# Building one-hot tiles on VectorE: three wide operations per set of eight tokens, or sixteen narrow ones

## The chip, the cores and the metric

The kernel runs on one core of one Trainium2 chip. The metric is device time in microseconds (us). One core has five engines that run their own instruction streams and meet at semaphores: TensorE (PE, matmuls), VectorE (DVE), ScalarE (ACT), GpSimd (POOL) and SyncE (SP, which here only issues DMAs).

## The reference

One inference step of a two-layer decoder: layer 0 is an mLSTM mixer, layer 1 a sliding-window attention, and each is followed by a PEER channel mixer. 256 prompt tokens and 8 sample tokens go through it together, 264 in all. What matters here is PEER: each token chooses 128 of 16,384 experts (eight heads, sixteen experts each), named by a pair of keys (i, j) of 128 each, and gets a gate for each.

```python
idx = top_i[:, :, 0, :, None] * N_KEYS + top_i[:, :, 1, None, :]   # i * 128 + j, then the best 16 per head
gate = jax.nn.softmax(best_s, axis=-1)
a = jax.nn.gelu(jnp.einsum('td,ted->te', xb, jnp.take(u, ib, axis=0)))
out = jnp.einsum('te,ted->td', a * gb, jnp.take(v, ib, axis=0))
```

## The kernel before, in words

The kernel does not gather experts. It computes gelu(x·u) for all 16,384 experts, as 128 "units" of 128 experts each (index i or row `i` of `w3`), multiplies the result by a dense gate array that is zero where a token did not choose the expert, and multiplies by all of v. Each weight unit (128x1024, float32) is split into a high and a low part of reduced width, and each product is done as three matmuls.

The stream of the units of u is a pipeline of four engines. SP loads a unit into a ring of four. ACT casts each half of it (128x512) to `split` (line 859, `high`). POOL subtracts to get the low half (line 1608, `lows`), reading two operands in SBUF and writing one. PE runs 24 matmuls of 264 columns on each half (line 387, `x_tile`); ACT then evacuates the unit with Gelu (line 919). There are four half buffers, so POOL's next subtraction can only start when PE has released a half and ACT has cast it.

The dense gate array is built in the last half of that stream, in sets of eight tokens, 33 sets for each of the two layers (`SETS`). For set n:

- VectorE builds, for each of the eight tokens, two 128x128 one-hot tiles in `hot` (in the `scb` area). The partition is the token's choice (128 of them), the column is the key. `of_j` has a 1 where the column equals j, `of_i` has the gate where the column equals i. `turned` holds i, j and gate with one column per token. This is `one_hots`, lines 1300, 1301 and 1304. `hot` has two sets.
- PE multiplies them (`gate_set`, 16 matmul instructions of 128 columns, into `pb`), then runs two units of u.
- VectorE multiplies the result, read from PSUM, into `w3` (`apply`, line 1311), then multiplies two rows of `w3` with the Gelu of the two units that PE ran after the gate set (`take_row`, line 1318, both inputs in SBUF).

The order on VectorE is, for set n: one-hots of set n+1, `apply(n)`, two rows. It is a loop of 15 passes, two sets each, for each layer; three sets stand ahead of the loop or behind it. PE's order is: wait for `hot` of set n, gate set n, unit, unit. So the one-hots of set n+1 must be ready when PE has run the two units of set n, or PE waits.

Of the kernel before, what the change touches and what calls it, by code (L numbers as in the profile page):

```python
# [24 lines left out]
ALU = mybir.AluOpType  # L25
# [3 lines left out]
P = 128  # L29
# [18 lines left out]
NK = 128  # L48
# [82 lines left out]
def _build(nc, io, ctx):  # L131
# [5 lines left out]
    def sem(name):  # L137
        if name not in sems:
            sems[name] = ctx.enter_context(nc.semaphore(name))
        return sems[name]  # L140
# [35 lines left out]
    def cst(name, rows=P):  # L176
        a, n = CONSTS[name]
        return const[0:rows, a:a + n]
# [4 lines left out]
    ident, iota, ones = cst("ident"), cst("iota"), cst("ones")  # L183
# [34 lines left out]
    turned = top[:, 0:3 * T].rearrange("p (k t) -> p k t", k=3)  # L218
# [98 lines left out]
    hot = scb.rearrange("p (s k t n) -> p s k t n", s=2, k=2, t=8)  # L317
# [840 lines left out]
    def _(dve):  # L1158
        V = nc.vector
# [109 lines left out]
        def peer(L):  # L1269
# [8 lines left out]
            for a, (t0, n) in enumerate(TILES):  # L1278
                last = V.tensor_reduce(gsum[0:n, a, :], best_s[0:n, a], AX.X, ALU.add)
            link(last)  # L1280
            for a, (t0, n) in enumerate(TILES):
                last = V.reciprocal(gsum[0:n, a, :], gsum[0:n, a, :])
            link(last)
            for a, (t0, n) in enumerate(TILES):
                last = V.tensor_tensor(best_s[0:n, a], best_s[0:n, a], gsum[0:n, a, :].rearrange(
                    "p (h o) -> p h o", o=1).to_broadcast([n, PH, TOPK]), ALU.mult)
# [1 line left out]
            dve.wait_ge(sem("choice_turned"), L + 1)  # L1288
            V.tensor_copy(turned[:, :, :], pb[:, 0:3, 0:T]).then_inc(sem("choice_kept"), 1)
            dve.wait_ge(sem("choice_kept"), L + 1)  # L1290
            every_key = iota.rearrange("p (o n) -> p o n", o=1).to_broadcast([P, 8, NK])

            def per_token(row, it, s):

                return row[:, bass.ds(it * 16 + 8 * s, 8)].rearrange("p (t o) -> p t o", o=1).to_broadcast([P, 8, NK])

            def one_hots(it, s):

                of_i, of_j = hot[:, s % 2, 0], hot[:, s % 2, 1]
                V.tensor_tensor(of_i, every_key, per_token(turned[:, 0], it, s), ALU.is_equal)  # L1300
                V.tensor_tensor(of_j, every_key, per_token(turned[:, 1], it, s), ALU.is_equal).then_inc(  # L1301
                    sem("hot_plain"), 1)
                dve.wait_ge(sem("hot_plain"), it * 2 + (n0 + s + 1))
                V.tensor_tensor(of_i, of_i, per_token(turned[:, 2], it, s), ALU.mult).then_inc(sem("hot"), 1)  # L1304

            def apply(it, s):

# [12 lines left out]
            n0 = SETS * L  # L1320
            n_r = (NK - SPREAD_AT) * L
            dve.wait_ge(sem("ones_written"), EXP_AT * (L + 1))
            one_hots(0, 0)
            one_hots(0, 1)
            for s in range(2):
                dve.wait_ge(evacuated, peer_groups[L] - NK + SPREAD_AT + 2 * s)
                if s:
                    dve.wait_ge(sem("row_gated"), n_r + 2)
                apply(0, s)
                if s == 0:  # L1330
                    one_hots(0, 2)
                for k in range(2):
                    take_row(0, SPREAD_AT + 2 * s + k, n0 + s + 1)
# [53 lines left out]
        r = lambda i, a=0, b=T: R[:, i, a:b]  # L1387
# [58 lines left out]
        for h in range(HA):  # L1446
# [20 lines left out]
            for a in range(4):  # L1467
                last = V.tensor_tensor(qn[:, :, a, 0:NSM], q[:, :, TP:T], n_new[:, h], ALU.mult)
# [8 lines left out]
            for s in range(2):  # L1477
                last = V.tensor_scalar(wk[:, s, :], pb[:, s, :], gcol[:, 8 + HA * s + h:9 + HA * s + h], None, ALU.mult)
# [22 lines left out]
        link(V.tensor_tensor(res, res, sq, ALU.add))  # L1501
        norm(0, U_OUT + DC)
        peer(0)
        norm(1)

# [10 lines left out]
        for half in range(2):  # L1516
            rr = slice(half * HD, (half + 1) * HD)
            base = qbd[rr, 0, 0, 2 * half:2 * half + 1]
            for G in range(2):
                dst = bass.AP(base.tensor, base.offset + G * (P + 8),  # L1520
                              [[pitch, HD], [4, 2], [1, 2], [2 * P + 16, NSM]])
                last = V.tensor_copy(dst, qb[rr, 4 * G:4 * G + 4, TP:T].rearrange("p (a c) b -> p a c b", c=2))
# [45 lines left out]
        for i in range(8):  # L1568
# [14 lines left out]
            if i == 3:  # L1583
                dve.wait_ge(sem("att_s_out"), 1)
                for half in range(2):
                    rr = slice(half * HD, (half + 1) * HD)
                    src = pb[rr, 1, 256:256 + NSM * 16].rearrange("p (b a h c) -> p a c b h", b=NSM, h=2, c=2)
                    last = V.tensor_copy(ot[rr, :, TP:T].rearrange("p (a c) b -> p a c b", c=2),
                                         src[:, :, :, :, half])
                last.then_inc(sem("att_s_done"), 1)  # L1590
        att_keep(6)
        att_keep(7)
        norm(2, U_BO)
        peer(1)
        norm(3)

# [236 lines left out]
```

## Time and profile before

| | |
|---|---|
| median of three runs | 2559.77 us (2559.47 to 2562.77) |
| profiled execution | 2562.77 us, its span 2561.0 us |
| PE, matmuls | 91% busy |
| VectorE | 67% busy |
| ScalarE | 44% busy |
| GpSimd | 42% busy |
| loop over the sets, layer 0 | about 805 to 1062 us of the span |
| loop over the sets, layer 1 | about 1904 to 2162 us of the span |

The median is what a change is compared with; the profile shows one execution, and an engine's busy time there includes time in which an instruction of its own was started but held up. How busy an engine is over the whole span says little here, since the stages have different limits: the loop over the sets is read by itself.

### The profile page before, as it was taken

To read this page: it belongs to the slowest core of one execution; us is meant where nothing else is said; L and a number is where in the kernel's file an instruction comes from. 1 tells how busy PE (TensorE), PEld (TensorE's weight loads), DVE (VectorE), ACT (ScalarE), POOL (GpSimd) and SP (SyncE) were. 2 spreads that over 40 slices of the span, in tenths; PEclk is the share of its full clock that TensorE was granted. 3 is DMA by queue.
4 is the path that set the end of the run, shared out by engine and by line. 5 is a ranking of instruction groups with operands and counts; after the bars stand their busy time and mean duration, and the time that the engine had idled before them with its cause. 6 is when DMAs were issued, how large, how long until landed. Compare 5 with 4: busy or idle time off the path is not lost.

```text
span 2561.0 us, 50876 instructions
## 1 busy us (share of the span) xinstructions
PE 2330.9 (91%) x17330; PEld 2150.4 (84%) x17330; DVE 1714.8 (67%) x3066; ACT 1136.4 (44%) x2231; POOL 1076.8 (42%) x754
## 2 busy tenths in 40 slices
PE   7889999999949889899999888999589888999998
PEld 6855445799949889899999776999589888999997
DVE  6414444339998999755555644199979998555555
ACT  5523333256633333355555543466343333555554
POOL 5711110279948888300000230799588885000000
PEclk9999999999979999999999989999889999999999
DMA  4487886445524333355555532445333333555553
GB/s 160 136 230 295 328 321 253 150 149 172 172 83 139 123 123 123 123 180 180 180 180 180 181 112 99 147 161 178 107 120 123 118 124 114 180 180 180 180 180 107
DMA packets 105490, 420.80 MB, mean 164 GB/s; under 512 B 12101, under 2 KB 12701, under 8 KB 95945
## 3 DMA queue, kind: packets, MB, share of 16 engines
q1 hardware_dynamic: 92728, 335.28, 39.1%
q0 software_dynamic: 12400, 83.47, 9.4%
q8 instruction: 45, 0.74, 0.1%
q10 hardware_dynamic: 288, 1.08, 0.1%
q14 instruction: 29, 0.24, 0.0%
HBM read 375.14 MB, written 44.63 MB: 164 GB/s over the span
## 4 chain that ended last, share of the span: by engine, by line
PE 63%; issue 13%; POOL 12%; DVE 10%; ACT 1%; DMA 1%; DVEq 0%; POOLq 0%; ACTq 0%; SPq 0%
PE pa L387 39%; PE pb L387 24%; POOL split L1608 12%; DVE scb L1301 3%; DVE scb L1304 2%; DVE big L1318 2%; DVE scb L1300 1%; DMA raw<-in_units 1%; ACT top L919 0%; DVE big L1437 0%; ACT big L887 0%; DVE big L1539 0%; POOLq L1607 0%; DVE big L1535 0%; DVE big L1311 0%
## 5 line engine op out<-in xcount | busy, mean ns | idle before, releaser
L859 ACT CAST split<-raw 128x512 fp32r<-128x512 f32 x1176 | 720.9, 619 | 1005.9 <-PE pa L387 726.5
L1608 POOL TENSOR_TENSOR split<-raw,split 128x512 fp32r<-128x512 f32 x664 | 1027.9, 1572 | 291.1 <-ACT split L859 281.4
L387 PE MATMUL pa<-xh,split 128*128 128x264 f32 x5280 | 1005.9, 289 | 117.0 <-POOL split L1608 93.1
L387 PEld LDWEIGHTS pa<-xh,split 128*128 128x128 f32 x5280 | 840.2, 191 | 126.8 <-POOL split L1608 85.4
L387 PE MATMUL pa<-xl,split 128*128 128x264 f32 x2640 | 756.8, 287 | 0.0
L1207 DVE TENSOR_TENSOR split<-raw,split 128x512 fp32r<-128x512 f32 x512 | 354.2, 692 | 304.7 <-ACT split L859 304.7
L387 PEld LDWEIGHTS pa<-xl,split 128*128 128x128 f32 x2640 | 507.1, 192 | 0.0
L387 PE MATMUL pa<-wsplit,split 128*128 128x264 f32 x3072 | 417.8, 285 | 6.6 <-DVE wsplit L1355 6.6
L387 PE MATMUL pb<-wsplit,split 128*128 128x264 f32 x3072 | 416.1, 284 | 0.0
L387 PEld LDWEIGHTS pa<-wsplit,split 128*128 128x128 f32 x3072 | 393.3, 189 | 6.9 <-issue 6.9
L387 PEld LDWEIGHTS pb<-wsplit,split 128*128 128x128 f32 x3072 | 391.9, 189 | 0.0
L387 PE MATMUL pb<-scb 128*128 128x128 f32 (+2 forms) x1080 | 139.3, 282 | 49.1 <-DVE scb L1304 49.1
L387 PEld LDWEIGHTS pb<-scb 128*128 128x128 f32 (+1 forms) x1080 | 129.1, 194 | 56.2 <-DVE scb L1304 55.0
L1657 POOL DMA_DIRECT2D big<-in_kw_in x1 | 1.2, 1192 | 389.4 <-DVE big L1180 389.4
L1318 DVE TENSOR_TENSOR big<-big,top 128x264 f32 (+1 forms) x128 | 140.1, 1129 | 19.3 <-ACT top L919 11.5
L387 PE MATMUL pa<-big,raw 128*128 128x264 f32 x640 | 150.4, 390 | 2.5 <-ACT big L1046 1.7
L387 PEld LDWEIGHTS pa<-big,raw 128*128 128x128 f32 x640 | 119.6, 190 | 37.0 <-issue 16.6
L1304 DVE TENSOR_TENSOR scb<-scb,top 128x1024 f32<-128x1024 f32 x66 | 134.9, 2043 | 8.8
L1215 DVE MAX8 top<-scb 128x8 f32<-128x128 f32 (+1 forms) x192 | 47.1, 321 | 104.2 <-ACT scb L924 103.8
L1301 DVE TENSOR_TENSOR scb<-const,top 128x1024 f32<-128x1024 f32 x66 | 115.2, 1745 | 0.0
L1355 DVE TENSOR_TENSOR wsplit<-big,wsplit 128x264 fp32r<-128x264 f32 x256 | 109.3, 427 | 1.1 <-ACT wsplit L968 1.1
L968 ACT CAST wsplit<-big 128x264 fp32r (+1 forms) x256 | 104.6, 409 | 6.0 <-DVE big L1311 6.0
(241 smaller groups left out, 1841.6 us busy)
## 6 DMA issues: line engine op xcount, KB each, us to landing
raw<-in_units SPq DMA_DIRECT2D x636, 512.0 KB, 3.3
big<-in_state_in POOLq DMA_DIRECT2D x20, 1024.0 KB, 8.3
out_state_out<-big POOLq DMA_DIRECT2D x20, 1024.0 KB, 5.3
halves<-in_state_in POOLq DMA_DIRECT2D x12, 1024.0 KB, 9.1
out_state_out<-halves POOLq DMA_DIRECT2D x12, 1024.0 KB, 5.3
out_c_prompt<-big POOLq DMA_DIRECT2D x4, 1024.0 KB, 5.1
bias_rows<-scb POOLq DMA_DIRECT2D x1, 3072.0 KB, 39.0
big<-in_skeys POOLq DMA_DIRECT2D x2, 1024.0 KB, 7.5
```

The source lines that it names most:

```text
L387: return pe.matmul(out, lhs, rhs, start=start, stop=stop)
L859: nc.scalar.copy(split[:, 2 * (n % 2) + half, 0, :], ring[:, slot, half * 512:(half + 1) * 512]).then_inc(high_done, 1)
L968: nc.scalar.copy(wsplit[:, i % 4, 0, :], big[:, bass.ds(it * (4 * T) + i * T, T)] if it is not None else w3[:, i, :]).then_inc(sem("w_high ...
L1207: V.tensor_tensor(split[:, 2 * (n % 2) + half, 1, :], ring[:, slot, o], split_f[:, 2 * (n % 2) + half, 0, :], ALU.subtract).then_inc(low_d ...
L1215: last = V.max(s[:, o], v)
L1300: V.tensor_tensor(of_i, every_key, per_token(turned[:, 0], it, s), ALU.is_equal)
L1301: V.tensor_tensor(of_j, every_key, per_token(turned[:, 1], it, s), ALU.is_equal).then_inc(sem("hot_plain"), 1)
L1304: V.tensor_tensor(of_i, of_i, per_token(turned[:, 2], it, s), ALU.mult).then_inc(sem("hot"), 1)
L1318: V.tensor_tensor(w, w, gelu[:, i % RING, :], ALU.mult).then_inc(sem("row_gated"), 1)
L1355: V.tensor_tensor(wsplit[:, i % 4, 1, :], big[:, bass.ds(it * (4 * T) + i * T, T)], wsplit_f[:, i % 4, 0, :], ALU.subtract).then_inc(sem(" ...
L1608: nc.gpsimd.tensor_tensor(split[:, v, 1, :], ring[:, (a + k) % RING, o], split_f[:, v, 0, :], ALU.subtract).then_inc(low_done["pool"], 1)
L1657: pool.dma_start(kw[:, :, :, 0:WINDOW - 1], io["kw_in"]).then_inc(sem("kw_in"), 16)
```

## The change

`one_hots` is written anew. The three operations on 128x1024 (compare with i, compare with j, multiply by the gate), with a semaphore between the second and the third, become sixteen operations on 128x128. For each token one `tensor_scalar` compares the row of keys with the token's j, and another compares it with the token's i and multiplies by the gate in the same instruction. The values of the token are operands of one column (one value per partition, here called pointer scalars): one for the first kind, two for the second. The result is the same, `hot` has the same layout, and only the last of the sixteen signals PE.

```diff
-            every_key = iota.rearrange("p (o n) -> p o n", o=1).to_broadcast([P, 8, NK])
-
-            def per_token(row, it, s):
-
-                return row[:, bass.ds(it * 16 + 8 * s, 8)].rearrange("p (t o) -> p t o", o=1).to_broadcast([P, 8, NK])
 
             def one_hots(it, s):
 
-                of_i, of_j = hot[:, s % 2, 0], hot[:, s % 2, 1]
-                V.tensor_tensor(of_i, every_key, per_token(turned[:, 0], it, s), ALU.is_equal)
-                V.tensor_tensor(of_j, every_key, per_token(turned[:, 1], it, s), ALU.is_equal).then_inc(
-                    sem("hot_plain"), 1)
-                dve.wait_ge(sem("hot_plain"), it * 2 + (n0 + s + 1))
-                V.tensor_tensor(of_i, of_i, per_token(turned[:, 2], it, s), ALU.mult).then_inc(sem("hot"), 1)
+                for t in range(8):
+                    c = it * 16 + (8 * s + t)
+                    i_col, j_col, g_col = (turned[:, r, bass.ds(c, 1)] for r in range(3))
+                    V.tensor_scalar(hot[:, s % 2, 1, t, :], iota, j_col, None, ALU.is_equal)
+                    last = V.tensor_scalar(hot[:, s % 2, 0, t, :], iota, i_col, g_col, ALU.is_equal, ALU.mult)
+                last.then_inc(sem("hot"), 1)
```

On VectorE, in the loop over the sets, this stands before the change, from the one-hots of the next set to `apply` (ISA and REGISTER_ALU are work of the sequencer, which computes the addresses that depend on the loop counter; `scb` holds `hot`, `const` the keys, `top` the array `turned`):

```order
L1300 ISA [waits gates_spread]
L1300 TENSOR_TENSOR scb<-const,top 128x1024
L1301 ISA
L1301 TENSOR_TENSOR scb<-const,top 128x1024
L1303 REGISTER_ALU
L1304 ISA [waits hot_plain]
L1304 TENSOR_TENSOR scb<-scb,top 128x1024
L1338 REGISTER_ALU
L1308 REGISTER_ALU [waits row_gated]
L1311 ISA [waits gates_spread]
L1311 TENSOR_TENSOR big<-big,pb 128x128x8
```

After the change the same place reads so; the first four rows stand eight times in all, the wait only the first time:

```order
L1297 ISA [waits gates_spread]
L1297 TENSOR_SCALAR scb<-const,top 128x128
L1298 ISA
L1298 TENSOR_SCALAR scb<-const,top 128x128
L1333 REGISTER_ALU
L1303 REGISTER_ALU [waits row_gated]
L1306 ISA [waits gates_spread]
L1306 TENSOR_TENSOR big<-big,pb 128x128x8
```

Three operations, one of which waited for the two before it, became sixteen that wait for none of their own; what follows on VectorE, and everything on PE, ACT, POOL and SP, stands as before.

## Rows read from the trace of the kernel before

**Rows 1.** The page, chain of work that ended last, by line.

```profile
PE pa L387 39%; PE pb L387 24%; POOL split L1608 12%; DVE scb L1301 3%; DVE scb L1304 2%; DVE big L1318 2%; DVE scb L1300 1%; DMA raw<-in_units 1%; ACT top L919 0%; DVE big L1437 0%; ACT big L887 0%; DVE big L1539 0%; POOLq L1607 0%; DVE big L1535 0%; DVE big L1311 0%
```

**Rows 2.** Timeline, VectorE, one pass: start us, us, engine line op.

```profile
840.66 1.21 DVE L1300 TENSOR_TENSOR scb<-const,top 128x1024 f32<-128x1024 f32 x1
841.80 1.21 DVE L1301 TENSOR_TENSOR scb<-const,top 128x1024 f32<-128x1024 f32 x1
843.15 2.10 DVE L1304 TENSOR_TENSOR scb<-scb,top 128x1024 f32<-128x1024 f32 x1
845.17 1.21 DVE L1311 TENSOR_TENSOR big<-big,pb 128x1024 f32 x1
846.61 2.75 DVE L1318 TENSOR_TENSOR big<-big,top 128x264 f32 x2 [0.23 <-ACT top L919]
849.28 1.21 DVE L1300 TENSOR_TENSOR scb<-const,top 128x1024 f32<-128x1024 f32 x1
850.41 2.31 DVE L1301 TENSOR_TENSOR scb<-const,top 128x1024 f32<-128x1024 f32 x1
852.87 2.07 DVE L1304 TENSOR_TENSOR scb<-scb,top 128x1024 f32<-128x1024 f32 x1
854.87 1.21 DVE L1311 TENSOR_TENSOR big<-big,pb 128x1024 f32 x1
...
857.87 1.21 DVE L1300 TENSOR_TENSOR scb<-const,top 128x1024 f32<-128x1024 f32 x1
```

**Rows 3.** Timeline of the same pass, POOL.

```profile
842.02 7.05 POOL L1608 TENSOR_TENSOR split<-raw,split 128x512 fp32r<-128x512 f32 x4 [1.91 <-ACT split L859]
849.61 7.71 POOL L1608 TENSOR_TENSOR split<-raw,split 128x512 fp32r<-128x512 f32 x4 [0.54 <-ACT split L859]
```

**Rows 4.** Timeline of the same pass, PE (gate sets, first matmul of a unit) and ACT.

```profile
845.48 1.95 PE L387 MATMUL pb<-scb 128*128 128x128 f32 x16
847.18 0.37 PE L387 MATMUL pa<-xh,split 128*128 128x264 f32 x1
848.91 0.62 ACT L859 CAST split<-raw 128x512 fp32r<-128x512 f32 x1 [2.32 <-PE pa L387]
855.00 2.05 PE L387 MATMUL pb<-scb 128*128 128x128 f32 x16 [1.77 <-DVE scb L1304]
```

**Rows 5.** Line 1318 on VectorE: duration ns min/median/max.

```profile
L1318 DVE TENSOR_TENSOR big<-big,top x128: 419/1312/1524, 798.1 to 2161.5; 128x264 f32 x120, 128x264 f32<-128x264 f32 x8
```

**Rows 6.** Timeline, VectorE, attention stage, where GpSimd is idle.

```profile
1502.60 0.17 DVE L1541 TENSOR_SCALAR big<-big 128x4 f32<-128x4 f32 x1
1502.68 0.16 DVE L1542 TENSOR_TENSOR big<-big 128x4 f32<-128x4 f32 x1
...
1506.09 0.28 DVE L1567 TENSOR_SCALAR big<-big 128x128 f32<-128x128 f32 x1
1506.28 0.68 DVE L1535 SCALAR_TENSOR_TENSOR big<-pa,big 128x512 f32<-128x512 f32 x1
```

**Rows 7.** Groups of ACT by line and shape: no pointer scalar, and two.

```profile
L887 ACT ACTIVATE big<-big,cols 128x264 f32<-128x264 f32 x32 | 18.4, 601 | 11.1 <-DVE big L1190 11.1
L880 ACT ACTIVATE big<-big 128x264 f32<-128x264 f32 x32 | 11.2, 423 | 24.8 <-DVE big L1184 24.8
```

**Rows 8.** Timeline, VectorE and POOL, the choice of experts.

```profile
572.82 11.71 DVE L1236 TENSOR_TENSOR scb<-top 128x256 f32<-128x256 f32 x8
574.26 2.74 POOL L1608 TENSOR_TENSOR split<-raw,split 128x512 fp32r<-128x512 f32 x2 [0.16 <-ACT split L859]
```

**Rows 9.** Timeline, VectorE, first projections, GpSimd subtracting beside the second row.

```profile
61.61 0.36 DVE L1411 TENSOR_SCALAR big<-big 128x288 f32<-128x288 f32 x1
...
64.53 1.40 DVE L1411 TENSOR_SCALAR big<-big 128x288 f32<-128x288 f32 x1
```

**Rows 10.** Line 1300: duration ns min/median/max, and its sequencer's address work.

```profile
L1300 DVE TENSOR_TENSOR scb<-const,top x66: 1209/1212/2311, 776.5 to 2155.2; 128x1024 f32<-128x1024 f32 x66
L1300 DVEq FUSED_REGOPS  x60: 57/63/75, 804.9 to 2153.9; - x60
```

## Prediction

> **What bounds the kernel now.** I read the chain of waits first, by line: it lies on PE for 63%, on GpSimd's subtraction for 12%, and on the lines of the change for 6% (1300, 1301 and 1304) [rows 1]. So the edit touches a piece of the path. The chain says where, not how much, so I turned to the timeline of one pass of the loop over the sets, in the middle of layer 0. A pass (two sets) repeats after 857.87 - 840.66 = 17.2 us [rows 2], 8.6 us a set; 15 passes a layer, two layers, 60 sets. In it PE waits once, 1.77 us, for line 1304 [rows 4]. Without that wait a set would take (17.2 - 1.8)/2 = 7.7 us: the floor that PE sets.
>
> VectorE is never idle for more than 0.23 us in the pass, but it does not work all that time. The same comparison takes 1.21 us, or 2.31 [rows 2, 10]; the row product takes 0.42 us at least and 1.31 in the median [rows 5]. The long ones are those that start while GpSimd subtracts. One such hold-up costs 2.31 - 1.21 = 1.10 us. GpSimd's four subtractions take 7.05 and 7.71 us [rows 3], where two take 2.74 elsewhere [rows 8]: they are held up as well. Only line 1311, one of whose inputs is in PSUM, always takes 1.21 us. So VectorE and GpSimd take turns at a way into SBUF, an instruction at a time. That they alternate strictly is in the choice stage: eight operations of VectorE with nothing between them take 11.71 us, 1.46 each, one for each subtraction that ACT and PE release [rows 8]; and line 1301, which stands ready directly behind 1300, lets a waiting subtraction through first (the 2.31 at 850.41).
>
> **A clock for one set.** Zero is the first matmul after a gate set (847.18 [rows 4]). The first subtraction asks at 849.61 - 847.18 = 2.43 [rows 3], the others 1.46 apart: 3.89, 5.35, 6.81. Each keeps VectorE out for 1.10. Let h be the start of `apply`, right behind the last one-hot operation. The gate set starts at h + 0.13 (854.87 against 855.00) and its units 1.70 later (845.48 to 847.18), so the next zero is h + 1.83, and that is the period. `apply` takes 1.44 until the first row product (845.17 to 846.61), and two free row products some 0.8 (estimated, from 0.42 each), so the next one-hots start at h + 2.24, which is 0.41 on the new clock. Checked on before: one-hots start at 849.28 = 2.10, `apply` at 854.87 = 7.69, period 9.5, and the next zero would be 856.7; the other set of the pass takes 7.7. Their mean is the 8.6.
>
> **The change, part by part.** *Removed:* three operations, 1.14 and 1.35 from start to start (840.66, 841.80, 843.15; the second holds the semaphore, 0.2) and 1.13 for the third, together 3.6 us when nothing holds them up. The semaphore's 0.2 us goes for good.
>
> *Added:* sixteen narrow operations. A `tensor_scalar` of 128x128 from SBUF to SBUF with one pointer scalar takes 0.28 us, and the next instruction starts 0.19 us after it; one with four columns and an immediate lets the next start after 0.08 [rows 6]. It runs at about 0.5 ns a column (0.36 us for 288 columns [rows 9], 0.28 for 128), where line 1300 needs 1.1 (1.14 us for 1024): its columns are cheap, its start is not. No row shows two pointer scalars on VectorE. From below the second is free: 0.19. From above it costs VectorE what it costs ScalarE: two add 0.601 - 0.423 = 0.178 us, 0.09 each [rows 7], so 0.28. I take 0.26, near the upper end, since ScalarE shows that they are fetched one after the other. A pair then costs 0.45 us, eight pairs 3.6 us, exactly what goes: unhindered, the edit is worth nothing. With a free second pointer it is 3.1, and 0.5 us a set is saved in plain work.
>
> *Turns.* This decides. The narrow form takes turns too: line 1411, the same kind of instruction, takes 0.36 us alone and 1.40 beside a subtraction [rows 9]. Before, VectorE got 1.14 us of work done for each subtraction it let pass; now it gets what fits between two that come 1.46 apart, 1.46 - 1.10 = 0.36 us, which is two narrow operations. Start at 0.41: until 2.43 there is room for 2.02/0.45 = 4.5 pairs, nine operations or ten. The second and third subtraction each let two more through, and so does the gap behind the third. With ten that makes sixteen behind the third: h = 5.35 + 0.1 (the operation in progress) + 1.10 + 0.4 = 6.95, period 8.8. With nine, the sixteenth falls behind the fourth: h = 6.81 + 0.07 + 1.10 + 0.14 = 8.12, period 9.95. Nine and ten are equally near, and passes alternate, so I take the mean, 9.4 against 8.6: +0.77 us a set, 60 sets, +46 us. The few sets outside the loop count nothing.
>
> *Rest.* `apply` hides the fourth subtraction in the first case, and in the second nothing is left to hide. GpSimd, delayed by at most one narrow operation, runs at its own pace of about 1.3 us; that gains nothing, since it is PE that waits, and it waits for `hot`. The clock granted to PE cannot give it back: I count with the same matmul times, as the gate sets here take 1.95 to 2.05 us [rows 4]. The sum: 2562.8 (the profiled execution, 1.8 above its span) + 46 = 2609, and as that execution is 3.0 above the median of the runs, 2606 to compare with 2559.8.
>
> **A rule that speaks for the opposite.** The rows give 0.19 us from start to start [rows 6]. The Trainium skill (VectorE: DVE Perf Modes, the section on the TRN2 errata) gives an operation 58 cycles and half its columns at double rate, 122 cycles or 0.127 us at 0.96 GHz. By it sixteen would cost 2.0 us, they would be done in time, and the rival "on time" below would hold, with its 2506 us; the row is longer by half, and I go by the row.
>
> **The rivals.** *All sixteen fit:* the second pointer is nearly free (0.20 on average). Then 10 operations are done by 2.43, 12, 14 and 16 behind the next three, h = 6.75, period 8.6 as now. With GpSimd's and VectorE's jitter 8.4 to 8.8: 2548 to 2572. For it: the lower bound. Against it: ScalarE's rows.
>
> *On time, and faster:* `hot` is ready before PE has run its two units, at about 5.75. It decides when all sixteen are through before the third subtraction asks: 5.35 - 0.41 - 2 x 1.10 = 2.74 us, 0.17 each, or when the narrow form keeps its turn over several instructions or needs none (a comparison might run at 1.1 ns a column and need one way into SBUF only, as line 1311 does). PE's wait is gone, 7.7 a set: -0.9 x 60 = -54, 2506. For it: it needs only 0.02 to 0.09 us less an operation, and the pointer of an operation that is held up may be read meanwhile. Against it: 0.19 is measured, and lines 1411 and 1236 yield to every subtraction.
>
> *Worse:* the sequencer works out an address for every one of the sixteen, 57 to 75 ns each [rows 10], besides handing it over. If an operation takes 0.28 or more, eight are done by 2.43, one or two pass per gap, and the last ones fall behind the fourth subtraction in every set: 10 to 11 us, +1.4 to +2.4 a set, 2644 to 2700.
>
> **How the numbers follow.** The forecast (8.8 to 9.95 a set) has 0.45, its own range 2572 to 2641. All sixteen fit has 0.22; on time has 0.21; worse has 0.12. A measurement of this kernel tells 0.2%, some 5 us, from no change. Faster: on time, and 0.09 of "all fit" = 0.30. Within 0.2%: 0.07. Slower: 0.45 + 0.12 + 0.06 = 0.63. The range leaves out half of on time and most of worse: 2510 to 2650.
>
> **What would show it.** In the timeline of a pass: the narrow operations 0.19 to 0.28 us apart while GpSimd is idle, and between two subtractions just two of them, the first lengthened by about 1.1; subtractions near 1.3 us each, no longer 1.8; PE's wait ahead of a gate set 1.0 to 2.2 us and in most sets, for line 1298 where it was for line 1304. The forecast is wrong if PE runs gate sets without a wait, if the narrow operations run through beside a subtraction, or if they are under 0.17 us apart.

## The result: slower by 2.8%

The changed kernel takes 2633.38 us (2632.88 to 2633.67, four runs) against 2561.22 us (2559.47 to 2562.77) before, a ratio of 1.0282, 95% interval 1.0267 to 1.0297. That is 72 us more, where 46 were forecast. The profiled execution has a span of 2639.8 us, 8 more than those of the timed runs, so the traces differ by 79 us.

**Where the time went.** The stretches of the two loops, from the windows view of both kernels. Columns: stretch, its length, busy us (and instructions) of PE, PE's weight loads, VectorE, ScalarE and GpSimd, PE's granted clock, the DMA share and GB/s. Before:

```profile
805.00:1062.00 257.00, 232.57 (x1919) 229.61 (x1918) 244.41 (x180) 91.72 (x180) 213.01 (x117) 0.99 0.37 122
1062.00:2561.00 1499.00, 1386.42 (x11051) 1359.76 (x11049) 1019.71 (x1829) 708.87 (x1419) 496.85 (x324) 0.97 0.46 152
```

After:

```profile
806.00:1105.00 299.00, 242.34 (x1911) 237.08 (x1909) 277.06 (x575) 91.79 (x180) 150.99 (x116) 0.97 0.31 103
1105.00:2640.00 1535.00, 1392.89 (x11042) 1364.50 (x11042) 1053.09 (x2255) 708.76 (x1418) 428.98 (x324) 0.96 0.44 148
```

The same work of the loop of layer 0 (180 instructions of ScalarE in both) takes 299 us and not 257. (The 1920 matmuls of PE in thirty sets are 64 a set, 16 of the gate set and 48 of two units: a unit is 24 matmuls, 12 on each half, and not 24 on each as the description of the kernel has it.) What follows, with layer 1, takes 36 more; 42 + 36 is all of the 79 but one. VectorE is busy for 33 us more in the loop of layer 0, and GpSimd for 62 us less: its subtractions are no longer held up for long, and it gains nothing by that.

From the page of the changed kernel, the groups (busy us, mean ns of one, idle time before it):

```profile
L1298 DVE TENSOR_SCALAR scb<-const,top 128x128 f32<-128x128 f32 x528 | 347.1, 657 | 0.0
L387 PE MATMUL pb<-scb 128*128 128x128 f32 (+2 forms) x1080 | 152.6, 299 | 111.8 <-DVE scb L1298 111.8
...
L1297 DVE TENSOR_SCALAR scb<-const,top 128x128 f32<-128x128 f32 x528 | 206.5, 391 | 3.2
```

The page's chain of waits names the same two lines, but it is followed back over only a quarter of the span, so its shares are not to be set beside those of [rows 1]. The telling row is PE's: it stood 111.8 us idle ahead of gate sets, for line 1298. Lines 1297 and 1298 have means of 391 and 657 ns, far above what they take alone: the timeline shows why.

**One set.** Timeline of the changed kernel, VectorE and POOL, with the gate sets and the first matmul of a unit from PE (start us, us, engine, line, operation, idle time before it and its releaser):

```profile
864.08 2.05 PE L387 MATMUL pb<-scb 128*128 128x128 f32 x16 [2.13 <-DVE scb L1298]
...
865.88 0.37 PE L387 MATMUL pa<-xh,split 128*128 128x264 f32 x1
866.27 0.29 DVE L1297 TENSOR_SCALAR scb<-const,top 128x128 f32<-128x128 f32 x1
...
868.10 0.28 DVE L1297 TENSOR_SCALAR scb<-const,top 128x128 f32<-128x128 f32 x1
868.29 1.43 DVE L1298 TENSOR_SCALAR scb<-const,top 128x128 f32<-128x128 f32 x1
868.32 1.31 POOL L1603 TENSOR_TENSOR split<-raw,split 128x512 fp32r<-128x512 f32 x1 [4.38 <-ACT split L859]
869.64 0.28 DVE L1297 TENSOR_SCALAR scb<-const,top 128x128 f32<-128x128 f32 x1
869.78 2.72 POOL L1603 TENSOR_TENSOR split<-raw,split 128x512 fp32r<-128x512 f32 x2
869.84 1.32 DVE L1298 TENSOR_SCALAR scb<-const,top 128x128 f32<-128x128 f32 x1
871.08 0.28 DVE L1297 TENSOR_SCALAR scb<-const,top 128x128 f32<-128x128 f32 x1
...
872.68 1.26 POOL L1603 TENSOR_TENSOR split<-raw,split 128x512 fp32r<-128x512 f32 x1 [0.17 <-ACT split L859]
872.70 1.32 DVE L1298 TENSOR_SCALAR scb<-const,top 128x128 f32<-128x128 f32 x1
873.95 1.21 DVE L1306 TENSOR_TENSOR big<-big,pb 128x1024 f32 x1
874.08 2.05 PE L387 MATMUL pb<-scb 128*128 128x128 f32 x16 [2.13 <-DVE scb L1298]
```

Read it against [rows 2 to 4]. Nine narrow operations run freely, up to 868.10. The tenth starts at 868.29, 0.03 us ahead of the first subtraction, and takes 1.43 us: it was started, but did not get in. From there VectorE and GpSimd alternate, and in each turn of 1.45 us VectorE gets two narrow operations through, one free and one held up. The sixteenth lies behind the fourth subtraction, PE stands for 2.13 us, and gate sets are 10.00 us apart. Every other set lets ten through ahead of the first subtraction and takes as long; it is shown below, where the step that failed is told.

### The profile page after: what moved, and what is told of

It is laid out like the page before. It is cut to its first block and busy times, and to the rows that moved or that the text cites. A ratio compares the mean times of both kernels' runs of the same rounds, so it can differ in the third digit from the quotient of the medians.

```text
span 2639.8 us, 52454 instructions
## 1 busy us (share of the span) xinstructions
PE 2348.9 (89%) x17330; PEld 2164.7 (82%) x17330; DVE 1785.9 (68%) x3924; ACT 1136.4 (43%) x2231; POOL 941.0 (36%) x754
## 5 line engine op out<-in xcount | busy, mean ns | idle before, releaser
L1603 POOL TENSOR_TENSOR split<-raw,split 128x512 fp32r<-128x512 f32 x664 | 892.0, 1355 | 500.4 <-ACT split L859 478.8
L1298 DVE TENSOR_SCALAR scb<-const,top 128x128 f32<-128x128 f32 x528 | 347.1, 657 | 0.0
L387 PE MATMUL pb<-scb 128*128 128x128 f32 (+2 forms) x1080 | 152.6, 299 | 111.8 <-DVE scb L1298 111.8
L387 PEld LDWEIGHTS pb<-scb 128*128 128x128 f32 (+1 forms) x1080 | 139.4, 207 | 123.5 <-DVE scb L1298 122.3
L1297 DVE TENSOR_SCALAR scb<-const,top 128x128 f32<-128x128 f32 x528 | 206.5, 391 | 3.2
L387 PE MATMUL pb<-big 128*128 128x128 f32 (+6 forms) x514 | 99.5, 363 | 3.8 <-ACT big L908 3.2
```

What stands on the lines that cost most here:

```text
L387: return pe.matmul(out, lhs, rhs, start=start, stop=stop)
L1297: V.tensor_scalar(hot[:, s % 2, 1, t, :], iota, j_col, None, ALU.is_equal)
L1298: last = V.tensor_scalar(hot[:, s % 2, 0, t, :], iota, i_col, g_col, ALU.is_equal, ALU.mult)
L1603: nc.gpsimd.tensor_tensor(split[:, v, 1, :], ring[:, (a + k) % RING, o], split_f[:, v, 0, :], ALU.subtract).then_inc(low_done["pool"], 1)
```

## The experiments

The theory was the prediction's own: VectorE and GpSimd take turns at one way into SBUF, and the narrow form gets less work done in a turn. The rivals: the narrow form costs more in itself (the second pointer, the sequencer), or the way is not the cause. Each kernel was measured beside the kernel before. The two kernels with a short subtraction and the one with one pointer leave work out, as their expectations say.

**1. The keys read from PSUM, the rest of the change kept.** This takes away VectorE's need of the shared way and leaves all sixteen instructions. The keys are copied once into a bank of `pa`; for that, the units of the stream use two banks there and not four.

```diff
+    keys_ps = pa[:, 3, 0:NK]
-                pe.wait_ge(evacuated, it * RING + (g0 + i - 3))
-                x_tile(pa[:, (g0 + i) % 4, 0:T], ...)
+                pe.wait_ge(evacuated, it * RING + (g0 + i - 1))
+                x_tile(pa[:, (g0 + i) % 2, 0:T], ...)
+            V.tensor_copy(keys_ps, iota)
-                    V.tensor_scalar(hot[:, s % 2, 1, t, :], iota, j_col, None, ALU.is_equal)
+                    V.tensor_scalar(hot[:, s % 2, 1, t, :], keys_ps, j_col, None, ALU.is_equal)
```

> The sixteen narrow operations of the change, but the row of keys is read from PSUM (a copy of it in a bank that the units no longer use, since they take turns on two banks instead of four). The output is the same. VectorE then has no tensor input in SBUF in these operations. Theory 'turns' (each narrow operation that meets a subtraction of GpSimd is held up some 1.1 us, and only two pass between two subtractions): the hold-ups go, although the operations themselves get longer, since columns from PSUM cost 1.04 ns (0.26 and 0.32 us from start to start, 4.6 us a set instead of 3.6). A set takes 7.7 to 8.2 us, in all 2510 to 2540 us, faster than both. Rival 'starts' (sixteen starts and their address work cost too much by themselves): 1 us more work a set than in the changed kernel, 2633 + 60 = 2690 us.

Measured: 2499.38 us (2498.61 to 2501.75) against 2560.91, ratio 0.9759 (0.9742 to 0.9775): 134 us below the changed kernel, 62 below the kernel before. The same sixteen instructions, and each takes longer by itself; their output still goes into SBUF. Its two kinds by duration (ns, min/median/max), and the loop of layer 0 by the windows view:

```profile
L1299 DVE TENSOR_SCALAR scb<-pa,top x528: 329/335/351, 777.3 to 2098.3; 128x128 f32<-128x128 f32 x176
...
L1300 DVE TENSOR_SCALAR scb<-pa,top x528: 389/396/405, 777.6 to 2098.5; 128x128 f32<-128x128 f32 x176
```

```profile
805.00:1033.00 228.00, 227.67 (x1920) 227.48 (x1919) 221.36 (x572) 91.81 (x180) 149.92 (x117) 1.00 0.41 136
```

And its timeline, VectorE and POOL:

```profile
867.87 1.30 POOL L1605 TENSOR_TENSOR split<-raw,split 128x512 fp32r<-128x512 f32 x1 [1.97 <-ACT split L860]
867.88 0.40 DVE L1300 TENSOR_SCALAR scb<-pa,top 128x128 f32<-128x128 f32 x1
```

The longest of 528 is 351 or 405 ns where it was 1.4 us, and nothing yields beside a subtraction. PE is busy for 227.67 of 228.00 us: this is the prediction's floor, 228/30 = 7.6 us a set (7.7 there), reached by removing the turns of the one-hots.

**2. The same for the three wide operations, and for a mix.** The wide comparisons read `keys_ps` (the multiplication must still read two operands in SBUF); in the mix, one wide comparison from PSUM makes `of_j` and eight narrow operations from PSUM make `of_i`.

```diff
-            every_key = iota.rearrange("p (o n) -> p o n", o=1).to_broadcast([P, 8, NK])
+            every_key = keys_ps.rearrange("p (o n) -> p o n", o=1).to_broadcast([P, 8, NK])
```

> The three wide operations of the kernel before, with the keys of the two comparisons read from PSUM, two banks for the units. The output is the same. Theory 'turns': the two comparisons are never held up and hold up nobody; only the multiplication and the rows still take turns. A set takes about 8.0 us, 2510 to 2545 us in all. Rival 'starts': nothing changes in number or length of the operations, 2561 us as before.

> One wide comparison with j and eight narrow operations with two pointer scalars (compare with i, times gate), keys from PSUM, two banks for the units. The output is the same. Plain work 1.14 + 8 x 0.32 = 3.7 us a set, and no part of it takes turns with GpSimd. Theory 'turns': PE's floor or near it, 2505 to 2535 us. Rival 'starts': nine starts instead of three, 2561 to 2600 us.

Measured: 2505.44 us (ratio 0.9781, 0.9764 to 0.9797) and 2499.34 us (0.9758, 0.9741 to 0.9774). With the keys in PSUM the form of the operations decides 6 us, with the keys in SBUF 72. The narrow form has one merit left here: its product with the gate needs no second operand in SBUF but a pointer.

**3. Two banks alone, the control of 1 and 2.** The wide and the narrow kernel with only the edit of the banks.

> Control for the three others: the kernel before, with the units of u on two PSUM banks instead of four. Both theories: no change, 2561 us within 5. If it is slower or faster by more, the others are to be read against it.

> Control for narrow_psum: the changed kernel, keys from SBUF, with the units of u on two PSUM banks instead of four. The two banks gave the kernel before 9 us at the ends of the loop and nothing inside it. Expected 2633 - 9 = 2624 us, within 8. What narrow_psum (2499 us) gained beyond that is due to where the keys are read.

Measured: 2551.73 us (ratio 0.9968, 0.9954 to 0.9982) for the wide one and 2641.35 us (1.0328, 1.0307 to 1.0350) for the narrow one. The second is a miss: it was to be some 9 us faster than the changed kernel, as the wide one is, and is 8 slower. Inside the loops both keep the pattern of their parents; in the narrow one PE waits ahead of a gate set as before:

```profile
864.15 2.05 PE L387 MATMUL pb<-scb 128*128 128x128 f32 x16 [2.21 <-DVE scb L1298]
```

So the banks move 8 or 9 us, once in either direction. For the wide kernel the traces place it outside the loops: its span is 9.7 us shorter, the two loops by 0.3. For the narrow one they place nothing: its one profiled execution has a span 3.4 us shorter than that of the changed kernel (2636.4 against 2639.8), where the medians say 8 longer. Where those 8 us go, and why, stays open. Against the 142 us between this kernel and that of experiment 1, which differ in the keys alone, it is small.

**4. The subtraction made short.** In the stream of u, POOL subtracts 32 columns of each half and not 512, in the wide and in the narrow kernel. If turns are the cause, the two forms must come out alike.

```diff
-                        nc.gpsimd.tensor_tensor(split[:, v, 1, :], ring[:, (a + k) % RING, o], split_f[:, v, 0, :],
+                        nc.gpsimd.tensor_tensor(split[:, v, 1, 0:w], ring[:, (a + k) % RING, slice(o.start, o.start + w)],
+                                                split_f[:, v, 0, 0:w],
```

> The kernel before, with GpSimd's subtraction cut to 32 of its 512 columns for the units of u in both layers (the low parts of the other columns are left out, so the output is wrong). A hold-up is then 0.2 to 0.3 us instead of 1.1. To be read against narrow_short_pool. Theory 'turns': PE's floor of 7.6 to 7.7 us a set, 2495 to 2515 us. Rival 'starts': the same.

> The changed kernel, with GpSimd's subtraction cut to 32 of its 512 columns for the units of u (the other low parts are left out). Theory 'turns': plain work is 3.6 us a set in both forms, so the price of the change is gone: the same time as wide_short_pool within 8 us. Rival 'starts': the sixteen operations are as many as ever, and the change still costs most of its 72 us against wide_short_pool.

Measured: 2410.08 us (ratio 0.942, 0.9404 to 0.9436) and 2411.78 us (0.9424, 0.9408 to 0.9439). Alike, as turns require: 72 us between the forms have become less than 2. Both times are some 90 us below what was expected, as I had counted the loops alone. The choice of experts ahead of the loops is held up by the same subtractions [rows 8], and its end comes earlier: in the wide kernel the first `apply` of layer 0 starts at 747.2 us, where it started at 790.4, and two layers of 43 us make up nearly all of the 90. The plain work of both forms stands side by side here. Timeline, VectorE, wide, from the first comparison to `apply`:

```profile
761.79 1.22 DVE L1300 TENSOR_TENSOR scb<-const,top 128x1024 f32<-128x1024 f32 x1
...
765.43 1.21 DVE L1311 TENSOR_TENSOR big<-big,pb 128x1024 f32 x1
```

Narrow:

```profile
791.49 0.28 DVE L1297 TENSOR_SCALAR scb<-const,top 128x128 f32<-128x128 f32 x1 [0.20 <-issue]
791.69 0.34 DVE L1298 TENSOR_SCALAR scb<-const,top 128x128 f32<-128x128 f32 x1
791.95 0.28 DVE L1297 TENSOR_SCALAR scb<-const,top 128x128 f32<-128x128 f32 x1
...
795.20 1.20 DVE L1306 TENSOR_TENSOR big<-big,pb 128x1024 f32 x1
```

765.43 - 761.79 = 3.64 us and 795.20 - 791.49 = 3.71 us: a tie, and the more so as one of the narrow operations (793.76, not shown) is lengthened by 0.07 beside a short subtraction. The line with one pointer lets the next start after 0.20, the one with two after 0.26.

**5. The wide operations cut into four, without pointer scalars.** If it is the size of an instruction that loses turns, and not the pointers, twelve `tensor_tensor` of 256 columns must lose too.

```diff
-                V.tensor_tensor(of_i, every_key, per_token(turned[:, 0], it, s), ALU.is_equal)
+                for k in (0, 1):
+                    for q in range(4):
+                        part = hot[:, s % 2, k, 2 * q:2 * (q + 1)]
+                        last = V.tensor_tensor(part, some_keys, per_token(turned[:, k], it, s, q), ALU.is_equal)
```

> The kernel before, each of its three wide operations cut into four of 128x256 (twelve a set, no pointer scalars, 1.04 ns a column as before). The output is the same. Nine more starts at 0.07 us are 0.6 us a set. Rival 'starts': that is all, 2561 + 38 = 2600 us. Theory 'turns': an operation of 0.34 us passes once between two subtractions (0.36 us), so about six are done before the first, one or two pass in each gap, all four subtractions fall among the one-hots: 10.3 to 11.2 us a set, 2640 to 2720 us. No pointer scalar and no second read mode is in it, so if it comes out there, the length of an instruction alone does it.

Measured: 2660.22 us, ratio 1.0394 (1.0377 to 1.0411), slower than the narrow form. Timeline, VectorE and POOL:

```profile
866.92 4.96 DVE L1302 TENSOR_TENSOR scb<-const,top 128x256 f32<-128x256 f32 x8
868.67 5.74 POOL L1612 TENSOR_TENSOR split<-raw,split 128x512 fp32r<-128x512 f32 x4 [1.97 <-ACT split L859]
...
875.29 1.21 DVE L1315 TENSOR_TENSOR big<-big,pb 128x1024 f32 x1
...
877.42 0.75 DVE L1302 TENSOR_TENSOR scb<-const,top 128x256 f32<-128x256 f32 x2
```

Alone, two of them take 0.75 us, and one 0.41 at the least, so they start 0.34 apart and twelve would take some 4.1; here they take 875.29 - 866.92 = 8.4, since the four subtractions pass in between. Pointers are not needed for the loss. Some of it is plain work, though: 4.1 against 3.6 us.

**6. A mix in SBUF.** One wide comparison (`of_j`) and eight narrow operations with two pointers (`of_i`), all from SBUF: less plain work, no semaphore, and half the narrow operations.

```diff
+                V.tensor_tensor(hot[:, s % 2, 1], every_key, of_j.to_broadcast([P, 8, NK]), ALU.is_equal)
+                for t in range(8):
+                    last = V.tensor_scalar(hot[:, s % 2, 0, t, :], iota, i_col, g_col, ALU.is_equal, ALU.mult)
```

> One wide comparison with j (1.14 us) and eight narrow operations with two pointer scalars (0.26 each), all from SBUF: 3.2 us of plain work a set, 0.4 less than either kernel. The output is the same. Rival 'starts': by the plain work faster than before, 2535 to 2555 us. Theory 'turns': from 0.41 to 2.43 the wide one and three narrow ones, two in each gap: nine are done behind the third subtraction, just as with ten of sixteen: 8.6 to 8.9 us a set, 2560 to 2580 us.

Measured: 2561.71 us, ratio 1.0005 (0.9996 to 1.0015). By turns 2560 to 2580 was expected, by the starts alone 2535 to 2555. Turns it is. Plain work of 1.14 + 8 x 0.26 = 3.2 us and not 3.6 bought nothing.

**7. One pointer only.** The changed kernel with the gate left out of the second kind, so that all sixteen have one pointer.

```diff
-                    last = V.tensor_scalar(hot[:, s % 2, 0, t, :], iota, i_col, g_col, ALU.is_equal, ALU.mult)
+                    last = V.tensor_scalar(hot[:, s % 2, 0, t, :], iota, i_col, None, ALU.is_equal)
```

> The changed kernel without the multiplication by the gate in its second kind of operation, so that all sixteen have one pointer scalar (the gates are left out, the output is wrong). From start to start 0.195 us each instead of 0.195 and 0.26: 3.1 us of plain work a set instead of 3.6, half a microsecond less. Theory 'turns', with the step of the prediction: ten or eleven are done before the first subtraction, two pass in each gap, and the sixteenth lies behind the third subtraction, no longer the fourth. A set takes 8.6 us instead of 9.8: 1.2 us and 60 sets, 2561 us within 12, three times what the plain work explains. A rival without the step (time goes with the plain work): 2633 - 0.52 x 60 = 2602 us.

Measured: 2573.5 us, ratio 1.0062 (1.0043 to 1.0081), just above the 2561 +- 12 of the turns, and well below the 2602 of the rival. Timeline, VectorE and POOL:

```profile
867.19 0.28 DVE L1298 TENSOR_SCALAR scb<-const,top 128x128 f32<-128x128 f32 x1
867.28 5.63 POOL L1603 TENSOR_TENSOR split<-raw,split 128x512 fp32r<-128x512 f32 x4 [3.16 <-ACT split L859]
867.39 1.40 DVE L1297 TENSOR_SCALAR scb<-const,top 128x128 f32<-128x128 f32 x1
868.71 1.40 DVE L1298 TENSOR_SCALAR scb<-const,top 128x128 f32<-128x128 f32 x1
870.03 0.28 DVE L1297 TENSOR_SCALAR scb<-const,top 128x128 f32<-128x128 f32 x1
870.23 1.37 DVE L1298 TENSOR_SCALAR scb<-const,top 128x128 f32<-128x128 f32 x1
```

Twelve are through before the first subtraction (in every other set eleven), and the sixteenth lies behind the third: one turn less than in the changed kernel. A set takes 8.61 or 8.80 us, in turn. The second pointer is 8 x 0.26 - 8 x 0.20 = 0.5 us of plain work a set, 30 us in 60 sets. It cost 60, because those 0.5 us lost a whole turn of 1.45 in most sets.

## Why the prediction was right in sign and short in size

- **What bounds the loop** held. PE needs 7.6 us a set when nothing holds it up (experiment 1: 228 us for thirty sets); 7.7 was forecast.
- **The turns** held, by four kinds of evidence: two narrow operations in most of the turns in the trace; the loss gone when the keys are read from PSUM (experiment 1), or when the subtraction is short (4); and the loss there without pointers (5).
- **The plain work** held. 3.6 us against 3.6 was the sum, 3.71 against 3.64 is measured. The second pointer, which no row of before had shown, costs 0.06 us (0.20 to 0.26), and so is not free; 0.26 was taken. The lower bound of 0.19, on which the rival "all fit" rested, falls. Where it was made true, with one pointer (7), a set took 8.7 us in the mean, as that rival had said (8.6).
- **The clock of a set** held in the case of nine. The next one-hots start at 866.27 - 865.88 = 0.39 (0.41 forecast), the first subtraction asks at 868.32 - 865.88 = 2.44 (2.43), the turns are 1.45 long (1.46), `apply` starts at 873.95 - 865.88 = 8.07 (8.12), and the period is 10.00 (9.95).
- **Nine and ten as equally likely** held, too. The one-hots start 866.27 - 864.08 = 2.19 us behind the start of the gate set in one set and 876.08 - 874.08 = 2.00 in the next, and that gives nine in the one and ten in the other. Of the 60 sets of the two loops 18 run with nine and 18 with ten. Of the others, twelve run all sixteen freely, ten follow one of these with eight, and two are the first of their loop; the last section tells what lets a set run freely.
- **The step that failed is "With ten that makes sixteen behind the third", with its period of 8.8 us.** A set with ten takes 10.0 us like one with nine. Timeline of the changed kernel, VectorE, and of POOL the second subtraction:

```profile
876.08 0.28 DVE L1297 TENSOR_SCALAR scb<-const,top 128x128 f32<-128x128 f32 x1
...
878.09 0.35 DVE L1298 TENSOR_SCALAR scb<-const,top 128x128 f32<-128x128 f32 x1
878.35 1.39 DVE L1297 TENSOR_SCALAR scb<-const,top 128x128 f32<-128x128 f32 x1
879.66 1.48 DVE L1298 TENSOR_SCALAR scb<-const,top 128x128 f32<-128x128 f32 x1
879.76 1.29 POOL L1603 TENSOR_TENSOR split<-raw,split 128x512 fp32r<-128x512 f32 x1
...
882.68 1.32 DVE L1298 TENSOR_SCALAR scb<-const,top 128x128 f32<-128x128 f32 x1
```

The tenth, at 878.09, is free, and the eleventh is held up, as counted. But the twelfth starts at 879.66, only 0.10 us ahead of the second subtraction, and is held up as well. The gap lets one operation through and not the two that the prediction took for every gap, so that the sixteenth (882.68) lies behind the fourth subtraction again, and `apply` starts at 883.92 - 875.88 = 8.04 (6.95 forecast; 875.88 is the first matmul behind that gate set). All 18 sets with ten have one such gap, the first (4 sets) or the second (14). So both cases cost 10.0 us, not one 8.8 and the other 9.95. The thirty sets of the loop of layer 0 show +1.4 us a set (42 us), where the mean of the two cases gave +0.77 and nine in every set would give 9.95 - 8.6 = 1.35; the medians of the timed runs show 72/60 = 1.2.

- **GpSimd's speed-up gave nothing**, as forecast: the mean subtraction in the loop of layer 0 fell from 213.01/117 = 1.82 us to 150.99/116 = 1.30 us, while PE waited for `hot`.
- **The rule that spoke for the opposite.** The trace has 0.20 and 0.26 us from start to start, and the Trainium skill's (VectorE: DVE Perf Modes, the section on the TRN2 errata) 0.127 us is not met even by the kind with one pointer. "On time" with its 2506 us fell with it. That time was reached only in experiment 1, by another road: no turns.
- **"Worse"** came to pass in what it said of the turns, and not in its cause. The regular sets take the 10.0 us at its lower edge, their last operation falls behind the fourth subtraction in every one, and some gaps let only one through. But its cause, a start of 0.28 us or more with eight operations done ahead of the first subtraction, is not there: the starts are 0.20 and 0.26 us apart, and nine or ten are done. The sequencer's address work is longer for two pointers (93 to 105 ns against 57 to 82), and it is hidden behind operations of 0.28 us or more (ns, min/median/max of either line):

```profile
L1297 DVE TENSOR_SCALAR scb<-const,top x528: 272/279/1411, 776.1 to 2237.6; 128x128 f32<-128x128 f32 x176
L1297 DVEq FUSED_REGOPS  x480: 57/65/82, 806.2 to 2236.3; - x160
...
L1298 DVE TENSOR_SCALAR scb<-const,top x528: 330/342/1479, 776.3 to 2237.8; 128x128 f32<-128x128 f32 x176
L1298 DVEq FUSED_REGOPS  x480: 93/99/105, 806.3 to 2236.4; - x160
```

## What to carry to other kernels

When two engines take turns at a resource, an instruction of the one is worth what it gets done in a turn. Cutting a wide operation into narrow ones of the same total leaves the number of turns to the instructions, and half a microsecond of plain work can then cost a whole turn of 1.45 us (experiment 7). So first look in the timeline for instructions whose duration has two levels, 1.21 and 2.31, say; and before changing their form, see whether an operand can be read from another memory: the keys in PSUM made this kernel 2.4% faster than the one before, and the form of the operations then hardly mattered.

## What was not expected of the hardware

**Reading from PSUM costs little and takes no turn.** A narrow operation from PSUM takes 335 ns and 396 ns with one and two pointers, where 279 and 342 are the medians from SBUF, and the wide comparison takes 1.21 us from either when it runs alone. The comparisons of the wide kernel of experiment 2 stay there beside subtractions, too:

```profile
L1302 DVE TENSOR_TENSOR scb<-pa,top x66: 1208/1210/1225, 776.3 to 2101.7; 128x1024 f32<-128x1024 f32 x66
```

Of the rows of before only line 1311 had hinted at it. The Trainium skill (SBUF — State Buffer, Who interferes with whom) says that VectorE and GpSimd share one pair of ports, which an operation with two operands in SBUF, or a copy-like one at double rate, takes for a whole instruction while the other engine fully waits. The trace agrees for the wait, 1.43 us for an operation of 0.34. It also names the one that starts first as the winner. Here the tenth operation starts 0.03 us ahead of the subtraction and loses, and then the two alternate. How far ahead it must start can be read from all narrow operations in the loops of two traces. With two pointers, every one that started less than 0.093 us ahead of a subtraction was held up, and every one that started more than 0.106 ahead got through; with one pointer, in the kernel of experiment 7, those up to 0.046 us ahead were held up and those from 0.055 on got through. So the way is not taken at the start of an instruction, and with the second pointer it is taken some 0.05 us later. That the pointers are fetched before it is taken would explain this; it is not shown.

The comparisons have one tensor operand less in SBUF when the keys lie in PSUM. For the narrow form something else changes with that: its columns, 0.5 ns each from SBUF by the prediction's rows, may be slower from PSUM (335 against 279 ns in all). Whether it took turns because of where it read or because of how fast is not told apart by these runs.

**An operation that is held up costs less than the sum.** From start to start the held one takes 871.08 - 869.84 = 1.24 us, 0.98 above its free 0.26, where I had counted 1.10. That its pointers are fetched during the wait is what I suppose; no run tells it apart.

**The granted clock fell behind a wait of PE, and it cost nothing.** The windows view of the changed kernel, one stretch:

```profile
884.00:887.00 3.00, 2.94 (x14) 2.94 (x14) 2.65 (x8) 0.00 (x0) 0.00 (x0) 0.50 0.54 175
```

PE had been idle for 2.13 us, and the clock granted in the stretch behind the wait is 0.50, 1.2 GHz. The same wait stands ahead of other gate sets, such as that at 874.08, and those run in 2.05 us at full clock. The timeline of the set in question, PE and VectorE:

```profile
883.92 1.21 DVE L1306 TENSOR_TENSOR big<-big,pb 128x1024 f32 x1
884.06 3.59 PE L387 MATMUL pb<-scb 128*128 128x128 f32 x16 [2.13 <-DVE scb L1298]
...
886.26 0.29 DVE L1297 TENSOR_SCALAR scb<-const,top 128x128 f32<-128x128 f32 x1
...
889.89 1.21 DVE L1306 TENSOR_TENSOR big<-big,pb 128x1024 f32 x1
...
903.50 1.21 DVE L1306 TENSOR_TENSOR big<-big,pb 128x1024 f32 x1
```

The gate set takes 1.5 us longer, the units come later, and so do the subtractions that they release. All sixteen operations run freely, in 889.89 - 886.26 = 3.63 us, the prediction's 3.6, and PE goes into the next gate set without a wait, at 893.30, 9.24 us after the last. The set behind it starts worse and takes longer; from `apply` to `apply` the two take 889.89 - 883.92 = 5.97 and 903.50 - 889.89 = 13.61 us, 9.8 in the mean, slightly less than the 10.0 of a set at full clock. Of the twelve sets in the loops that run all sixteen freely, eleven stand behind a gate set slowed like this; the twelfth is the last of layer 1, where no subtractions are left. A delay of PE was a gain for the engine that PE waits for. The prediction had counted the clock as unchanged, and for the sum that was near enough.
